# First loads shared between two engines' queues: ScalarE issues three x tiles, SyncE the weights

### What is the reference?

```python
def reference(x, positions, attn_norm_gain, w_in, ...):
    cos, sin = rope_tables(positions)
    hn = rms_norm(h, attn_norm_gain)          # h = x
    proj = hn @ w_in                          # 1024 x 2304
    # q, k normalised per head and rotated on a quarter of the head's 64 dims
    # oa: sliding window of 128 with sinks; ob: three dilated windows, mixed
    h = h + concat([oa, ob]) @ w_out
    hn = rms_norm(h, mlp_norm_gain)
    return h + square(relu(hn @ w_up)) @ w_down
```

### What was edited?

ScalarE issues, ahead of its first table load, the two halves of x tile 0 and then the x tiles 1 and 2, on its own DMA queue. SyncE still issues the positions, the gains, the halves of weight pieces 0 and 1, and then goes on with weight piece 2 and x tiles 3 and 4. The buffers, semaphores and waits of those who use the data are the same.

```diff
@@ block.sync
             sp.dma_start(attn_gains[:], attn_gain).then_inc(gain_landed, 16)
-            for cols, x_sem, w_sems in ((FIRST, x_begun, w_begun), (REST, x_landed[0], w_landed)):
+            for cols, w_sems in ((FIRST, w_begun), (REST, w_landed)):
                 for w in range(2):
                     sp.dma_start(stage[:, w, cols], w_in[w][:, cols]).then_inc(w_sems[w], 16)
-                sp.dma_start(x_tile("rows", 0)[:, cols], x[0][:, cols]).then_inc(x_sem, 16)
-            load_x("rows", 1)
-            load_x("rows", 2)
             load_w(2)
             load_x("rows", 3)
             load_x("rows", 4)
@@ block.scalar
         def _(act):
+            for cols, x_sem in ((FIRST, x_begun), (REST, x_landed[0])):
+                act.dma_start(x_tile("rows", 0)[:, cols], x[0][:, cols]).then_inc(x_sem, 16)
+            for j in (1, 2):
+                act.dma_start(x_tile("rows", j), x[j]).then_inc(x_landed[j], 16)
             nc.scalar.preload_act_table_set("trig_and_small")
```

### What does the profiler show before the change?

One profiled execution on the slowest core, in us unless ns is written; L12 is line 12 of the kernel. 1 busy time (PEld: TensorE's weight loads), 2 busy tenths in 40 slices (PEclk: granted clock), 3 DMA queues, 4 the chain that ended last, 5 costly groups with the idle time before them and its releaser, 6 DMA issues. The chain is left out here.

```text
span 513.3 us, 9483 instructions; the slowest of 8 cores (509.2 to 513.3 us)
## 1 busy us (share of the span) xinstructions
PE 492.1 (96%) x3619; PEld 464.9 (91%) x3619; DVE 312.9 (61%) x593; ACT 246.1 (48%) x462; POOL 128.8 (25%) x280
## 2 busy tenths in 40 slices
PE   7987989999999999999998999999999999999996
PEld 7986979999999999999997897988998999899985
DVE  4587776686348663487767546365555555555553
ACT  3656743645326452456553443354545444544550
POOL 1466883471633532334404200000000000000000
PEclk9998999999999999999999999999999999999999
DMA  6964912211002110023220240266556666666622
GB/s 129 308 182 176 291 53 83 82 43 42 1 2 86 40 42 1 3 82 123 84 83 2 79 128 0 92 241 193 178 195 186 184 177 199 186 181 179 196 81 82
DMA packets 17757, 60.23 MB, mean 117 GB/s; under 512 B 2224, under 2 KB 2480, under 8 KB 17712
## 3 DMA queue, kind: packets, MB, share of 16 engines
q1 hardware_dynamic: 17712, 59.63, 37.5%
HBM read 58.57 MB, written 1.05 MB: 116 GB/s over the span
## 5 line engine op out<-in xcount | busy, mean ns | idle before, releaser
L1133 PE MATMUL proj_ps<-w_hi,xT_hi 128*128 128x256 f32 x456 | 134.1, 294 | 5.9 <-DVE w_lo L914 2.9
L1135 PE MATMUL proj_ps<-w_hi,xT_lo 128*128 128x256 f32 x456 | 129.9, 285 | 0.0
L1134 PE MATMUL proj_ps<-w_lo,xT_hi 128*128 128x256 f32 x456 | 129.8, 285 | 0.0
L1133 PEld LDWEIGHTS proj_ps<-w_hi,xT_hi 128*128 128x128 f32 x456 | 88.1, 193 | 7.7 <-issue 3.9
L1352 DVE TENSOR_TENSOR w_lo<-w_stage,w_hi 128x1024 fp32r<-128x1024 f32 x60 | 73.5, 1225 | 31.5 <-ACT w_hi L1329 31.5
L1134 PEld LDWEIGHTS proj_ps<-w_lo,xT_hi 128*128 128x128 f32 x456 | 88.3, 194 | 0.3
L1135 PEld LDWEIGHTS proj_ps<-w_hi,xT_lo 128*128 128x128 f32 x456 | 88.1, 193 | 0.0
L1329 ACT ACTIVATE w_hi<-w_stage 128x1024 fp32r<-128x1024 f32 x60 | 63.2, 1054 | 30.2 <-PE s_ps L1401 29.4
L1250 PE MATMUL up_ps<-xT_hi,w_hi 128*128 128x256 f32 (+1 forms) x272 | 76.6, 282 | 0.5 <-PEq L354 0.3
L1252 PE MATMUL up_ps<-xT_hi,w_lo 128*128 128x256 f32 (+1 forms) x272 | 76.5, 281 | 0.0
L1251 PE MATMUL up_ps<-xT_lo,w_hi 128*128 128x256 f32 (+1 forms) x272 | 76.5, 281 | 0.0
(11 more groups left out here) (143 smaller groups left out, 925.0 us busy)
## 6 DMA issues: line engine op xcount, KB each, us to landing
w_stage<-w_up_in SPq DMA_DIRECT2D x32, 512.0 KB, 4.1
w_stage<-w_down_in SPq DMA_DIRECT2D x32, 512.0 KB, 5.0
w_stage<-w_in_in SPq DMA_DIRECT2D x16, 512.0 KB, 4.6
w_stage<-w_out_in SPq DMA_DIRECT2D x8, 512.0 KB, 3.3
probs<-x_in SPq DMA_DIRECT2D x6, 512.0 KB, 8.8
mix<-x_in SPq DMA_DIRECT2D x4, 512.0 KB, 11.3
w_stage<-w_in_in SPq DMA_DIRECT2D x4, 256.0 KB, 7.6
v_b<-x_columns_in SPq DMA_DIRECT2D x2, 512.0 KB, 8.9
```

Source lines behind the costliest of these rows:

```text
L1133: nc.tensor.matmul(out, xT_hi[:, t, k, :], hi[:, :, k, :], start=(k == 0), stop=False)
L1134: nc.tensor.matmul(out, xT_hi[:, t, k, :], lo[:, :, k, :], start=False, stop=False)
L1135: ins = nc.tensor.matmul(out, xT_lo[:, t, k, :], hi[:, :, k, :], start=False, stop=(k == KT - 1))
```

### How long did it take before?

| | us |
|---|---|
| median of 3 runs (lowest, highest) | 513.93 (513.78, 514.28) |
| the profiled execution | 515.11 |
| its span on the slowest core (the other seven: 509.2 to 513.1) | 513.3 |
| PE busy, of that span | 492.1 (96%) |
| VectorE, ScalarE, GpSimd busy | 312.9, 246.1, 128.8 |
| DMA, mean over the span | 117 GB/s |

### What was expected?

TensorE was taken to set the end: its first matmul would start about 0.4 us earlier under even sharing, up to 1.6 us if weights lost nothing. Likeliest gain some 0.3 us, giving 513.6 us, 8 in 10 between 512.4 and 514.8.

### What happened to the run time?

New time over old: 1.0119, so slower.

The kernel became slower: 520.76 us (median of 4 runs, 519.58 to 534.4) against 514.11 us (4 runs, 513.78 to 514.8), ratio 1.0119 with a 95% interval of 1.0095 to 1.0144, or 6.1 us. The ratio leaves out the run of 534.4 us, in which one half of the cores ran at a lower clock; the other three took 519.58 to 521.66 us. The profiled execution took 519.58 us, its span on the slowest core, again core 7, 517.8 us (before 513.3).

What follows compares the result with a forecast made beforehand.

Steps and rivals of the forecast that it cites:

- That TensorE bounds the kernel and the change acts on its first matmul: TensorE sets the end; the change acts only on when its first projection matmul starts, at 13.88 us before.
- The later waits: TensorE's waits of 1.15 and 2.91 us, hanging on VectorE's splits, may swallow part of an earlier start.
- That two queues share evenly, half of the bytes each, so that the second weight half lands 1.2 us later, near 11.3 us: Loads at the start: weight chain then ends near 13.4 us and the first matmul starts about 0.4 us earlier.
- That the early queue might leave bandwidth unused, so that the weights lose nothing: Between 4 and 10 us, 50 to 170 GB/s against 395 later; then the matmul starts the full 1.6 us earlier.
- That the weight chain had 1.6 us to spare: Before the first projection matmul: weight chain done at 12.23 us, matmul at 13.88 us, x being the later chain.
- The way to the other side: x tiles take over half; second weight half 3 us later, matmul near 15.3 us, 515.3 us; slower by over 0.2%: 0.17.

### Why was the prediction wrong?

**The main cause.** With the change x goes through the DMA engines ahead of and beside the weights that the first projection matmul waits for, and that matmul's start moves from 13.88 to 17.95 us on the slowest core (median of the cores: from 13.0 to 17.0). TensorE, idle for 6.53 us ahead of it, starts at half clock, which costs 2.12 us more. What does it is x's bytes in front of the weights, not the second queue as such: SyncE alone, issuing the same x tiles ahead of the weights, took 521.4 us, as long as the change's 520.76, and with the weights on ScalarE's queue at the very beginning and x on SyncE's it was 515.97 us (before 514.88).

**That TensorE bounds the kernel and the change acts on its first matmul** was right. The later waits swallowed nothing: they are 1.14 and 2.90 us where they were 1.15 and 2.91, and 6.2 us of lag reached 53.3 us whole.

**That two queues share evenly, half of the bytes each, so that the second weight half lands 1.2 us later, near 11.3 us,** is the step that failed. On core 7, the slowest, VectorE scaled it at 14.46 us, not at 10.15. The queues shared packets and not bytes. Up to 5.8 us they had 259 and 291 packets, but nearly all of SyncE's were the small ones of the positions and the gains, which go ahead of the weights: x's queue had moved 0.49 MB, the weights' 0.02. That these small packets cost the weights their first turns is read from the counts; no run tried it alone. From then to 11.2 us it was 226 packets of x's queue and 223 of the weights', but 0.78 against 0.42 MB, because x tiles 1 and 2 have rows of 4 KB and the weight halves rows of 2 KB. With those x tiles cut into rows of 2 KB the bytes became 0.49 and 0.53 MB, and the ratio to before fell from 1.0119 (1.0095 to 1.0144) to 1.0084 (1.0069 to 1.0099). The Trainium skill says in "DMA: Bandwidth & Descriptors", section "Queues, rings and completion order", that each DMA engine takes turns between the queues it has work for, packet by packet, typically of 9 to 17 descriptors; the even packet counts here agree, but they do not show whether a turn is one row or several. x's 1.57 MB in all went in 576 packets of the profile, one for each of its 512 rows and 64 more, so a longer row is a larger packet.

**That the early queue might leave bandwidth unused, so that the weights lose nothing,** was half right and of no help: 1.71 MB had moved on core 7 by 11.2 us, against 0.99 MB before (1.68 to 2.33 against 0.99 to 1.89 over the cores), but what came in addition was x.

**That the weight chain had 1.6 us to spare** was wrong. It took the two chains as free of each other. VectorE takes x's low part behind both weights' low parts, so that with x early the matmul starts 0.60 us for that low part and 0.15 us behind it after the weight chain's end: 12.23 + 0.60 + 0.15 = 12.98 us at best, a gain of 0.9 us and not 1.6. On cores 0, 3 and 6 it was so already before: x's low part ended 0.60 us after the weights', back to back with them. So x, turned at 9.5 us in place of 11.7, could buy 0.9 us, and the weights lost more: their second half was scaled 4.31 us later and their two low parts took 2.13 us in place of 1.47. Together 12.98 + 4.31 + 0.66 = 17.95 us, the start that was measured.

**The clock was left out.** At 17 to 20 us the granted clock was 0.50, and from the first matmul to TensorE's next wait it took 17.78 us in place of 15.66. With 44 more transposes in the idle time, and the loads as the change has them, that stretch was back at 15.66 us on seven of eight cores and the kernel at 518.13 us, ratio 1.0072 in place of 1.0119. The difference of the ratios, 0.0047 of 514 us, is about 2.4 of the 6.1 us (the two intervals allow about 0.9 to 3.9).

**The way to the other side** that was named (the second half 3 us later, a start at 15.3 us, 515.3 us in all) was the right mechanism; the half was 4.3 us late, and missing from its price were the clock's part and the 0.75 us for x's low part behind the weights'.

x tile 0 alone on ScalarE cost 0.28% (516.43 us), x tiles 1 and 2 alone 0.48% (517.74 us). Together they cost 1.19%, but the intervals do not rule out the plain sum of 0.76%. How much of each is the late start and how much the clock was not measured.

### What carries over to other kernels?

Of loads that start together, ask which of them has the longest chain behind it, and in what order the engines take those chains; that load goes first, and a load that is needed later is kept behind it, on whatever queue. A second queue does not favour the load you care about: here it took turns with it, packet for packet, so that the queue with the longer rows moved more bytes, and tiny packets ahead of a load seem to have used up turns as large ones did. When a wait ahead of TensorE grows by some us, look at its granted clock behind the wait before you sum up, and give tiny loads that gate long chains (here the positions, 5.5 KB) a place ahead of the large ones.

### What did the runs show of the hardware that was not expected?

- A small load suffers from a second queue at once: the 5.5 KB of positions, issued first on SyncE's queue, at 1.77 us in all kernels, were in VectorE's hands at 3.40 to 3.56 us over the cores before and at 3.37 to 3.46 with x ahead on one queue, but at 3.93 to 5.72 with the change and at 3.97 to 7.66 us with the weights on ScalarE's queue.
- What one queue moves at the start differs between cores: by 9 us it was 0.47 to 1.09 MB before (core 7: 0.52) and 0.96 to 1.32 MB with x ahead (core 7: 1.04). All cores read the same weights and each its own x; whether that is the reason was not tried. Weights can move faster than on core 7 before: on ScalarE's queue, issued first, 0.84 MB of them had moved there by 9 us, beside 0.38 MB of SyncE's queue.
- VectorE's two low parts of the weights took 1.47 us before, when GpSimd was idle, and 2.13 us with the change (0.69 and 1.35), when GpSimd scaled the other halves beside the second (from 15.48 us, 2.62 us for two). The Trainium skill, "SBUF — State Buffer", section "Terms", says that these two engines arbitrate for one shared pair of ports and that the loser is blocked; the trace agrees as far as the times go.
- Whether a wait of 2.3 to 2.9 us costs clock differs between cores and runs of the same program. Before, all eight cores waited 2.90 or 2.91 us between 45 and 49 us; on cores 2 and 3 the granted clock stayed at 1.00 up to 55 us, on core 7 it was 0.82 from 44 to 49 us. Behind its wait of 2.46 us at 72.7 us core 7 fell to 0.72, while cores 1, 4 and 5 stayed at 1.00 behind 2.30 or 2.31 us; with the change core 7 stayed at 1.00 behind 2.29 us and core 2 fell to 0.72 behind 2.60. Core 7's fall of before is worth some 1.5 us (its lag shrank from 6.0 to 4.5 us past that place).
